# A hybrid decoder block on eight cores: the last query weights beside the ring, eight row buffers instead of ten, the expert query computed transposed, and the first eight expert indices taken from an 8x8 corner

## The chip, the cores and the metric

The kernel runs on the eight cores of one Trainium2 chip. Each core computes every eighth token (128 of 1024) of the output; nothing is exchanged between cores. The metric is the device time in microseconds of the slowest core. TensorE (PE) multiplies, VectorE (DVE) and ScalarE (ACT) work elementwise, GpSimd (POOL) issues the indirect gathers, SyncE (SP) issues the direct loads.

## The reference, cut to what matters

A block of two sub-layers: attention (stick-breaking heads and sparse heads), then a PEER layer. The change lies in the second. For each token, 8 heads pick 16 of 16384 experts each, by two lists of 128 keys whose sums are ranked, and each picked expert is a row of two 1024-vectors.

```python
def peer_ffn(h, w_query, sub_keys, expert_in, expert_out):
    q = (xt @ w_query).reshape(n_tok, PEER_HEADS, 2, PEER_QDIM // 2)
    s = jnp.einsum('nhpd,hpkd->nhpk', q, sub_keys).astype(jnp.float32)
    sv, si = lax.top_k(s, PEER_TOPK)
    cand = (sv[:, :, 0, :, None] + sv[:, :, 1, None, :]).reshape(n_tok, PEER_HEADS, PEER_TOPK * PEER_TOPK)
    cid = (si[:, :, 0, :, None] * PEER_NKEYS + si[:, :, 1, None, :]).reshape(n_tok, PEER_HEADS, PEER_TOPK * PEER_TOPK)
    top_s, top_p = lax.top_k(cand, PEER_TOPK)
    eid = jnp.take_along_axis(cid, top_p, axis=-1)
    g = jax.nn.softmax(top_s, axis=-1)
...
        a = jnp.einsum('cd,chkd->chk', xc, expert_in[ec])
        act = gc.astype(xc.dtype) * jax.nn.gelu(a, approximate=False)
        return jnp.einsum('chk,chkd->cd', act, expert_out[ec])
```

(128 tokens a core, 8 heads, 16 picks: 128 picks a token, and 128 gathers of 128 rows a core. PEER_QDIM is 256, everything is float32.)

## The kernel before, in words

Every engine has one program, written out in order; engines wait for each other by named semaphores. Up to about 342 us the kernel projects, attends and selects keys. Then come the up projections (line 555), the output projection (579), the residual and the second norm (lines 1067 to 1083), and the transposes of the normalised tokens h2 (595).

Weights arrive in chunks of 128x4096 f32 (2.1 MB) in a ring of three buffers, on SyncE's queue. A chunk is loaded once the chunk three places before it has been used (chunk_done). The query weights are chunks 17 to 20; chunk 20 shares its buffer with chunk 17 and goes out when the second query product is done.

The expert stage has eight rounds, one a head (c = 0 to 7):
- scores(c) on TensorE: the query product (line 609, h2T stationary, 256 columns of weights moving, eight steps), its result copied by ScalarE (828), two transposes (called from 614, shown at line 309), a second copy (832), the product with the keys (619), a third copy (834).
- route(c) on VectorE: best16 finds the 16 best of each of the two lists in five steps (lines 1095 to 1103), then the 16x16 sums (1132), their best eight and where they are (1136, 1137), the rest of the sixteen (1140 to 1142), and pick_rows, which turns places into expert indices eid (1113 to 1123). In round 0 pick_rows runs twice, first for eight picks, so that gathers can start.
- GpSimd issues the 128 gathers (line 1230), row j into rows[j % ROWBUFS]. It waits for the index, and from row ROWBUFS on for y_done, the product of row j - ROWBUFS.
- For each row j, VectorE takes the dot product with h2 (line 1170), ScalarE the GELU (842), VectorE makes a scaled identity (1162, always after the dot product of row j + 1), and TensorE multiplies it with the second half of the row into the result (631).

scores(0) and scores(1) run ahead of the rows. After dot product 16c + 3 VectorE runs route(c + 1), and TensorE scores(c + 2) at the same place. The row buffers lie in the rooms of the attention: four in h_room, five in kv_room, one in ada_room. After the last row come the norm, the residual and the store.

Of the kernel before, what the change touches and what calls it, by code (L numbers as in the profile page):

```python
# [10 lines left out]
ALU = mybir.AluOpType  # L11
# [4 lines left out]
P = 128  # L16
D = 1024
# [26 lines left out]
ROWBUFS = 10  # L44
# [14 lines left out]
SUM_EARLY = 12  # L59
ADA_DVE = 6  # L60
# [51 lines left out]
def hybrid_block(nc, I, out):  # L112
# [78 lines left out]
    q_peer, qT_peer = (work[:, n * HALF:n * HALF + 2 * HPC * P] for n in range(2))  # L191
# [26 lines left out]
    cand = route_tile(HPC * PK * PK).rearrange("p (h a b) -> p h a b", h=HPC, a=PK)  # L218
# [34 lines left out]
    with stack, nc.Block() as block:  # L253
# [3 lines left out]
        def _(sp):  # L257
# [37 lines left out]
            for n in range(4):  # L295
                chunk(C_QUERY + n, I["w_query"][n])
# [9 lines left out]
        def _(pe):  # L306
# [282 lines left out]
            sum_parts(3, 2)  # L589

# [8 lines left out]
            def scores(c):  # L599

                n, at = divmod(c * QC, HALF)
                ring_wait(pe, C_QUERY + n)
                w = ring[(C_QUERY + n) % RING][:].rearrange("p (k f) -> p k f", k=KC)
                if c:
                    pe.wait_ge(sem("qp_ready"), c)
# [34 lines left out]
        def _(act):  # L640
# [182 lines left out]
            def keep_scores(c):  # L823

                act.wait_ge(sem("qp_done"), c + 1)
                if c:
                    act.wait_ge(sem("qpT_done"), c)
                act.copy(q_peer, ps[:, 4, 0:2 * HPC * P]).then_inc(sem("qp_ready"), 1)
                act.wait_ge(sem("qpT_done"), c + 1)
                if c:  # L830
                    act.wait_ge(sem("s_done"), c)
                act.copy(qT_peer, ps[:, 5, 0:2 * HPC * P]).then_inc(sem("qpT_ready"), 1)
# [20 lines left out]
        def _(dve):  # L853
# [237 lines left out]
            def best16(n, src, other, v, ix):  # L1091
                for step in range(5):
# [14 lines left out]
            square = [P, HPC, PK, PK]  # L1107

            def pick_rows(c, first, n):

                at = slice(first, first + n)
                box = [P, HPC, n, PK]
                order.mark(dve.tensor_scalar(part_v[:, 0, :, at], topp_v[:, :, at], 4, None, ALU.logical_shift_right))
                order(dve.tensor_scalar(part_v[:, 1, :, at], topp_v[:, :, at], 15, None, ALU.bitwise_and))
                order(dve.tensor_copy(partf[:, :, :, at], part_v[:, :, :, at]))
                for b, dst in ((0, e1), (1, e2)):

                    order(dve.tensor_tensor(hot[:, :, at, :], partf[:, b, :, at].unsqueeze(3).broadcast_to(box),
                                            consts["iota16"].unsqueeze(1).unsqueeze(1).broadcast_to(box), ALU.is_equal))
                    order(dve.tensor_tensor(hot[:, :, at, :], hot[:, :, at, :],  # L1120
                                            idxf[:, :, b, :].unsqueeze(2).broadcast_to(box), ALU.mult))
                    order(dve.tensor_reduce(dst[:, :, at], hot[:, :, at, :], AX.X, ALU.add))
# [3 lines left out]
            def route(c):  # L1126

                dve.wait_ge(sem("s_ready"), c + 1)
                best16(2 * HPC, lambda r: s_all[:, c, r, :], lambda r: r_work[:, r, :], lambda r: val[:, r // 2, r % 2, :],
                       lambda r: idx_v[:, r // 2, r % 2, :])  # L1130
                order(dve.tensor_copy(idxf, idx_v))
                order(dve.tensor_tensor(cand, val[:, :, 0, :].unsqueeze(3).broadcast_to(square),
                                        val[:, :, 1, :].unsqueeze(2).broadcast_to(square), ALU.add))
                grid = cand[:, 0].rearrange("p a b -> p (a b)")
                rest = c_work[:, 0, :]
                order(dve.max(topv[:, 0, 0:8], grid))
                order(dve.max_index(topp_v[:, 0, 0:8], topv[:, 0, 0:8], grid))
                if c == 0:
                    pick_rows(c, 0, PK // 2)
# [6 lines left out]
                if c == 0:  # L1146
                    pick_rows(c, PK // 2, PK // 2)
                else:
                    pick_rows(c, 0, PK)
# [155 lines left out]
```

## Time and profile before

| | |
|---|---|
| median of 3 runs | 820.96 us (819.32 to 846.48) |
| the profiled execution | 817.5 us |
| its span, slowest core (core 0) | 815.7 us |
| spans of the eight cores | 810.9 to 815.7 us |
| PE busy | 646.2 us, 79% |
| DVE busy | 510.5 us, 63% |
| ACT busy | 167.3 us, 21% |
| POOL busy | 180.6 us, 22% |
| moved by DMA | 206.08 MB, mean 253 GB/s |

Each of the 40 slices of the page is 20.4 us long. A slice's digit is a busy share in tenths, and a matmul's end is modelled, so a high PE digit doesn't say that the array works at its peak. In the rows further down, "POOL DMA_INDIRECT" is the making of one gather's descriptors; the transfer follows it. "[12.64 <-PE ps L631]" behind a row means that the engine stood idle for 12.64 us before it, and that TensorE's work of line 631 ended that.

### The profile page before, as it was taken

What the parts mean: (1) busy time and instruction counts of PE and PEld (TensorE: products, weight loads), DVE (VectorE), ACT (ScalarE), POOL (GpSimd) and SP (SyncE); (2) the same over time, 40 slices, a digit from 0 to 9 for tenths busy, and PEclk for the clock granted to TensorE, in tenths of its full rate; (3) what the DMA queues carried; (4) which work ended last, traced back from release to release, by engine and by line L of the source; (5) the groups of instructions that cost most, each with busy time, mean ns of one, the idle gap of its engine ahead of it and who ended that gap; (6) DMA issues with size and microseconds to landing.
All of it is one profiled execution on the core that took longest, in us unless ns stands there. A gap on an engine that the chain in (4) does not pass through costs nothing.

```text
span 815.7 us, 6358 instructions; the slowest of 8 cores (810.9 to 815.7 us)
## 1 busy us (share of the span) xinstructions
PE 646.2 (79%) x2052; PEld 329.1 (40%) x2052; DVE 510.5 (63%) x1083; ACT 167.3 (21%) x401; POOL 180.6 (22%) x167
## 2 busy tenths in 40 slices
PE   3889998999999899998268677696776977639565
PEld 2835753444444577644133232333323333213121
DVE  5735657999990674423576584856747657485444
ACT  3036504010021355303120020200202002010002
POOL 1000100000000123000425425254242543415410
PEclk9589999999999799999779989999899998979999
DMA  8999572218901502155699999999999999999993
GB/s 231 321 332 337 206 264 94 104 59 298 327 10 52 184 24 78 53 206 206 225 335 335 339 335 332 329 341 337 339 333 330 336 337 330 336 339 334 334 339 123
DMA packets 28403, 206.08 MB, mean 253 GB/s; under 512 B 3665, under 2 KB 3665, under 8 KB 6865
## 3 DMA queue, kind: packets, MB, share of 16 engines
q0 software_dynamic: 21312, 153.63, 55.5%
q1 hardware_dynamic: 7056, 52.04, 19.3%
q8 instruction: 16, 0.26, 0.1%
q14 instruction: 17, 0.14, 0.1%
q10 hardware_dynamic: 2, 0.02, 0.0%
HBM read 205.14 MB, written 0.52 MB: 252 GB/s over the span
## 4 chain that ended last, share of the span: by engine, by line
PE 50%; DMA 28%; DVE 11%; issue 4%; SPq 2%; ACT 2%; POOL 1%; DVEq 0%; ACTq 0%; POOLq 0%
PE ps L631 12%; DMA kv_room<-in_experts,eid 11%; DMA h_room<-in_experts,eid 7%; PE ps L374 7%; PE ps L468 7%; DMA ada_room<-in_experts,eid 6%; PE ps L343 4%; PE ps L398 4%; DMA ring<-in_w_qsa 2%; SPq L277 2%; PE ps L505 2%; DMA ring<-in_w_ada_cols 2%; PE ps L555 2%; PE ps L579 2%; PE ps L522 2%
## 5 line engine op out<-in xcount | busy, mean ns | idle before, releaser
L631 PE MATMUL ps<-kv_room,h_room 128*128 128x512 f32 x256 | 125.4, 629 | 47.2 <-DVE h_room L1162 47.2
L631 PE MATMUL ps<-h_room 128*128 128x512 f32 x208 | 107.8, 655 | 59.6 <-DVE h_room L1162 59.6
L1170 DVE CUSTOM_DVE_ANT_0 sig<-kv_room,later 128x1024 f32<-128x1024 f32 x64 | 78.3, 1224 | 67.2 <-DMA kv_room<-in_experts,eid 67.1
L1170 DVE CUSTOM_DVE_ANT_0 sig<-h_room,later 128x1024 f32<-128x1024 f32 x52 | 63.7, 1225 | 64.1 <-DMA h_room<-in_experts,eid 64.0
L1230 POOL DMA_INDIRECT kv_room<-in_experts,eid x64 | 77.9, 1217 | 94.9 <-PE ps L631 90.0
L631 PEld LDWEIGHTS ps<-kv_room,h_room 128*128 128x128 f32 x256 | 48.1, 199 | 123.3 <-DVE h_room L1162 75.5
L1230 POOL DMA_INDIRECT h_room<-in_experts,eid x52 | 62.2, 1196 | 157.5 <-PE ps L631 99.0
L631 PEld LDWEIGHTS ps<-h_room 128*128 128x128 f32 x208 | 40.2, 206 | 124.0 <-DVE h_room L1162 86.5
L842 ACT ACTIVATE h_room<-h_room 128x1 f32<-128x1 f32 x128 | 26.0, 203 | 308.5 <-DVE h_room L1170 308.5
L1187 POOL DMA_DIRECT2D ada_room<-in_w_ada_rest x16 | 9.0, 565 | 222.1 <-DVE ada_row L948 156.3
L374 PE MATMUL ps<-h_room,ring 128*128 128x512 f32 x128 | 55.5, 594 | 1.3 <-ACT kv_room L700 0.8
L948 DVE SCALAR_TENSOR_TENSOR ada_row<-ada_room,small_sb,ada_row 128x512 f32<-128x512 f32 x64 | 49.5, 774 | 9.9 <-DMA ada_room<-in_w_ada_rest 7.6
L468 PE MATMUL ps<-ring,h_room 128*128 128x512 f32 x128 | 55.4, 593 | 0.0
L343 PE MATMUL ps<-ring,h_room 128*128 128x512 f32 x112 | 50.9, 614 | 3.9 <-DMA ring<-in_w_qix 2.6
L1162 DVE TENSOR_SCALAR h_room<-consts_sb,h_room 128x128 f32<-128x128 f32 x128 | 43.9, 343 | 0.1
L631 PE MATMUL ps<-ada_room,h_room 128*128 128x512 f32 x48 | 27.0, 690 | 18.9 <-DVE h_room L1162 18.8
L1000 DVE MAX8 small_sb<-work 128x8 f32<-128x1024 f32 x32 | 39.3, 1228 | 1.1
L1001 DVE MATCH_REPLACE8 work<-small_sb,work 128x1024 f32<-128x1024 f32 x32 | 38.7, 1208 | 0.0
L374 PEld LDWEIGHTS ps<-h_room,ring 128*128 128x128 f32 x128 | 24.2, 190 | 31.7 <-issue 29.7
L468 PEld LDWEIGHTS ps<-ring,h_room 128*128 128x128 f32 x128 | 24.2, 190 | 30.2 <-issue 30.1
L398 PE MATMUL ps<-ring,h_room 128*128 128x320 f32 x128 | 35.2, 433 | 0.0
L343 PEld LDWEIGHTS ps<-ring,h_room 128*128 128x128 f32 x112 | 21.8, 197 | 31.4 <-issue 26.7
(202 smaller groups left out, 790.1 us busy)
## 6 DMA issues: line engine op xcount, KB each, us to landing
ada_room<-in_w_ada_rest POOLq DMA_DIRECT2D x16, 1024.0 KB, 5.8
ring<-in_w_gate SPq DMA_DIRECT2D x4, 2048.0 KB, 9.2
ring<-in_w_query SPq DMA_DIRECT2D x4, 2048.0 KB, 9.4
ring<-in_w_ada_cols SPq DMA_DIRECT2D x3, 2048.0 KB, 16.8
h_room<-in_xT SPq DMA_DIRECT2D x16, 256.0 KB, 18.7
ring<-in_w_up SPq DMA_DIRECT2D x2, 2048.0 KB, 15.6
ring<-in_w_out SPq DMA_DIRECT2D x2, 2048.0 KB, 8.6
ada_room<-in_w_ada_cols SPq DMA_DIRECT2D x2, 1024.0 KB, 28.6
```

The costliest lines, as they stand in the source:

```text
L343: last = pe.matmul(bank(dst_bank), h_own(k), w[:, k, :], start=(k == 0), stop=(k == KC - 1))
L374: last = pe.matmul(bank(KSB_BANK[j] + half), w[:, k, j * P:(j + 1) * P], hT[:, k, half * HALF:(half + 1) * HALF], start=(k == 0), stop=(k ...
L398: last = pe.matmul(ps[:, SMALL_BANK[t % 3], 0:SMALL], hT[:, k, t * P:(t + 1) * P], w_s[:, k, :], start=(k == 0), stop=(k == KC - 1))
L468: last = pe.matmul(bank(4 + t % 4), hT[:, k, t * P:(t + 1) * P], w[:, k, :], start=(k == 0), stop=(k == KC - 1))
L631: last = pe.matmul(bank(half), diag[j % DIAGS], rows[j % ROWBUFS][:, D + half * HALF:D + (half + 1) * HALF], start=(j == 0), stop=(j == NP ...
L842: act.activation(gelus[:, j:j + 1], dots[:, j:j + 1], ACT.Gelu).then_inc(sem("gelu_done"), 1)
L948: ins = dve.scalar_tensor_tensor(block_cols, w, silu_c[:, j % 2 * 4 + k:j % 2 * 4 + k + 1], block_cols, ALU.mult, ALU.add)
L1000: order(dve.max(top8, work[:]))
L1001: order(dve.match_replace(work[:], top8, work[:], TAKEN))
L1162: dve.tensor_scalar(diag[j % DIAGS], ident, gelus[:, j:j + 1], gates[:, j:j + 1], ALU.mult, ALU.mult).then_inc(sem("diag_done"), 1)
L1170: dve.tensor_tensor_reduce(prod[j % 2], rows[j % ROWBUFS][:, 0:D], h2, 1.0, 0.0, ALU.mult, ALU.add, dots[:, j:j + 1]).then_inc(sem("dot_do ...
L1230: pool.indirect_dma_start(rows[j % ROWBUFS], None, I["experts"], bass.IndirectOffsetOnAxis(ap=eid[:, j:j + 1], axis=0)).then_inc(sem(f"row ...
```

## The change

Five edits, and nothing else in the program.

1. ROWBUFS goes from 10 to 8. The two buffers given up are at kv(8 * D) and kv(10 * D).
2. The last query chunk has a place of its own there, last_query. SyncE issues it right behind the first query chunk, after a wait for the attention's last sa_done; the ring then carries three query chunks.
3. scores(c) makes the query product with the weights stationary and h2T moving, per 128 query columns, so it comes out transposed. ScalarE's copy of the plain product and the two transposes are gone.
4. Round 0 takes its first eight picks after two of best16's five steps, from the 8x8 sums of the best eight of each list; best16's other steps and the 16x16 sums follow. The other rounds do what they did, in the same order.
5. IDLE_PRODUCTS = 2: ahead of its wait for h2, TensorE multiplies the identity twice with constants into a bank that nothing reads before it is overwritten.

```diff
-ROWBUFS = 10
+ROWBUFS = 8
...
-    rows = [hr(u * 2 * D, 2 * D) for u in range(4)] + [kv(u * 2 * D, 2 * D) for u in (0, 1, 2, 4, 5)] + [ada_room[:, 0:2 * D]]
+    rows = [hr(u * 2 * D, 2 * D) for u in range(4)] + [kv(u * 2 * D, 2 * D) for u in range(3)] + [ada_room[:, 0:2 * D]]
+    last_query = kv(8 * D, CHUNK)
...
-            for n in range(4):
+            chunk(C_QUERY, I["w_query"][0])
+            sp.wait_ge(sem("sa_done"), NT)
+            sp.dma_start(last_query, I["w_query"][3]).then_inc(sem("last_query_in"), 16)
+            for n in range(1, 3):
                 chunk(C_QUERY + n, I["w_query"][n])
...
+            for _ in range(IDLE_PRODUCTS):
+                pe.matmul(bank(7), ident, consts_sb[:, 0:HALF], start=True, stop=True)
...
-                for k in range(KC):
-                    if c == 0 and k % 4 == 0:
-                        pe.wait_ge(sem("h2T_ready"), k // 4 + 1)
-                    last = pe.matmul(ps[:, 4, 0:QC], h2T[:, k, :], w[:, k, at:at + QC], start=(k == 0), stop=(k == KC - 1))
-                last.then_inc(sem("qp_done"), 1)
-                pe.wait_ge(sem("qp_ready"), c + 1)
                 if c:
                     pe.wait_ge(sem("qpT_ready"), c)
-                transpose4(5, q_peer, 2 * HPC).then_inc(sem("qpT_done"), 1)
+                for r in range(2 * HPC):
+                    for k in range(KC):
+                        if c == 0 and r == 0 and k % 4 == 0:
+                            pe.wait_ge(sem("h2T_ready"), k // 4 + 1)
+                        last = pe.matmul(ps[:, 4, r * P:(r + 1) * P], w[:, k, at + r * P:at + (r + 1) * P], h2T[:, k, :],
+                                         start=(k == 0), stop=(k == KC - 1))
+                last.then_inc(sem("qp_done"), 1)
...
-                act.copy(q_peer, ps[:, 4, 0:2 * HPC * P]).then_inc(sem("qp_ready"), 1)
-                act.wait_ge(sem("qpT_done"), c + 1)
-                if c:
                     act.wait_ge(sem("s_done"), c)
-                act.copy(qT_peer, ps[:, 5, 0:2 * HPC * P]).then_inc(sem("qpT_ready"), 1)
+                act.copy(qT_peer, ps[:, 4, 0:2 * HPC * P]).then_inc(sem("qpT_ready"), 1)
...
+            def best_pairs(width):
+
+                order(dve.tensor_copy(idxf[:, :, :, 0:width], idx_v[:, :, :, 0:width]))
+                box = [P, HPC, width, width]
+                grid = cand_room[:, 0:HPC * width * width].rearrange("p (h a b) -> p h a b", h=HPC, a=width)
+                order(dve.tensor_tensor(grid, val[:, :, 0, 0:width].unsqueeze(3).broadcast_to(box),
+                                        val[:, :, 1, 0:width].unsqueeze(2).broadcast_to(box), ALU.add))
+                flat = cand_room[:, 0:width * width]
+                order(dve.max(topv[:, 0, 0:8], flat))
+                order(dve.max_index(topp_v[:, 0, 0:8], topv[:, 0, 0:8], flat))
+                return flat
...
+                best16(*lists, range(2))
+                if c == 0:
+                    best_pairs(PK // 2)
+                    pick_rows(c, 0, PK // 2, PK // 2)
+                best16(*lists, range(2, 5))
+                grid = best_pairs(PK)
```

How the instructions stand on three engines, from the programs as built (line numbers of before and of the changed kernel differ).

SyncE's loads ahead of the expert stage; ring0 to ring2 are the three ring buffers. Before:

```order
L268 DMA ring0<-in_w_out 128x4096
L268 DMA ring1<-in_w_out 128x4096
L268 DMA ring2<-in_w_query 128x4096
L268 DMA ring0<-in_w_query 128x4096
L268 DMA ring1<-in_w_query 128x4096
L268 DMA ring2<-in_w_query 128x4096
```

The changed kernel:

```order
L270 DMA ring0<-in_w_out 128x4096
L270 DMA ring1<-in_w_out 128x4096
L270 DMA ring2<-in_w_query 128x4096
L299 DMA kv_room<-in_w_query 128x4096
L270 DMA ring0<-in_w_query 128x4096
L270 DMA ring1<-in_w_query 128x4096
```

The last chunk moved from behind the other three to second place, and from ring2 into kv_room.

TensorE from the last conditioning product to the first key product; causal holds h2T here, kv_room the keys, work the copied query. Before:

```order
L546 MATMUL ps<-ada_row,consts_sb 128x512 x4
L595 MATMUL ps<-consts_sb,later 128x128 x8
L609 MATMUL ps<-ring2,causal 128x256 x8
L309 MATMUL ps<-consts_sb,work 128x128 x2
L619 MATMUL ps<-kv_room,work 128x128 x2
```

The changed kernel:

```order
L551 MATMUL ps<-ada_row,consts_sb 128x512 x4
L596 MATMUL ps<-consts_sb 128x512 x2
L602 MATMUL ps<-consts_sb,later 128x128 x8
L620 MATMUL ps<-causal,ring2 128x128 x16
L627 MATMUL ps<-kv_room,work 128x128 x2
```

Two products are added ahead of the transposes of h2, the query product has twice as many of half the width, and the transposes behind it are gone. (A float32 product is two instructions in the trace, a transpose one.)

VectorE in round 0, from the first maxima to the first eight indices. Before:

```order
L1095 MAX q_room<-ada_room 128x8 x2
L1097 MAX_INDEX idx<-q_room,ada_room 128x8 x2
L1099 MATCH_REPLACE q_room<-q_room,ada_room 128x128 x2
L1101 MAX q_room<-q_room 128x8 x2
L1103 MAX_INDEX idx<-q_room 128x8 x2
L1131 CAST q_room<-idx 128x32
L1132 TENSOR_TENSOR q_room<-q_room 128x256
L1136 MAX q_room<-q_room 128x8
L1137 MAX_INDEX topp<-q_room 128x8
```

The changed kernel:

```order
L1099 MAX q_room<-ada_room 128x8 x2
L1101 MAX_INDEX idx<-q_room,ada_room 128x8 x2
L1130 CAST q_room<-idx 128x2x8
L1133 TENSOR_TENSOR q_room<-q_room 128x64
L1136 MAX q_room<-q_room 128x8
L1137 MAX_INDEX topp<-q_room 128x8
L1115 TENSOR_SCALAR part<-topp 128x8
L1116 TENSOR_SCALAR part<-topp 128x8
L1117 CAST q_room<-part 128x2x8
L1120 TENSOR_TENSOR q_room<-q_room,consts_sb 128x8x8
L1122 TENSOR_TENSOR q_room<-q_room 128x8x8
```

Three steps of best16 no longer stand ahead of the first indices, and the sums are 64 instead of 256; the last five rows shown are pick_rows, which in before follows line 1137 on 128 elements.

## Rows read from the trace of the kernel before

**Rows 1.** The cores: span, and mean granted TensorE clock.

```profile
core 0: 815.7 us, clock 0.932
core 6: 814.8 us, clock 0.952
```

**Rows 2.** Windows of core 0: stretch, its length, busy us by engine, PEclk, DMA share, GB/s.

```profile
core 0: us, PE busy (x) PEld busy (x) DVE busy (x) ACT busy (x) POOL busy (x), PEclk, DMA share, GB/s
358.00:384.00 26.00, 23.62 (x71) 11.79 (x70) 9.32 (x12) 6.75 (x18) 0.00 (x0) 1.00 0.75 261
384.00:392.00 8.00, 6.56 (x32) 4.83 (x30) 3.57 (x19) 1.49 (x4) 0.00 (x0) 1.00 0.00 0
392.00:400.00 8.00, 0.74 (x5) 0.52 (x4) 7.21 (x32) 2.24 (x4) 3.34 (x4) 0.81 0.81 274
400.00:800.00 400.00, 277.49 (x628) 117.47 (x628) 250.95 (x656) 51.53 (x164) 151.38 (x125) 0.92 0.99 335
```

**Rows 3.** Chain that ended last, core 0, 380 to 397: start, length, what.

```profile
381.85 3.71 PE ps L609 x16
...
385.64 0.38 ACT work L828
...
386.54 0.38 ACT work L832
...
386.96 0.73 PE ps L619 x4
...
389.37 0.62 DVE q_room L1099 x3
...
391.19 0.19 DVE q_room L1131
391.41 0.43 DVE q_room L1132
...
393.35 0.30 DVE q_room L1118
...
395.74 0.99 POOL h_room L1230
```

**Rows 4.** Timeline of SyncE, core 0: start, length, and what.

```profile
358.43 33.06 SPq L268 DMA_DIRECT2D ring<-in_w_query  x4
```

**Rows 5.** The same chain, at the attention's last value product.

```profile
342.58 1.89 PE ps L522 x16
```

**Rows 6.** Timeline of core 0, first dot product.

```profile
404.42 1.23 DVE L1170 CUSTOM_DVE_ANT_0 sig<-h_room,later 128x1024 f32<-128x1024 f32 x1 [4.33 <-DMA h_room<-in_experts,eid]
```

**Rows 7.** Timeline of core 4, first gather and first dot product.

```profile
396.55 1.00 POOL L1230 DMA_INDIRECT h_room<-in_experts,eid  x1 [57.66 <-DVE eid L1123]
...
404.00 1.23 DVE L1170 CUSTOM_DVE_ANT_0 sig<-h_room,later 128x1024 f32<-128x1024 f32 x1 [3.10 <-DMA h_room<-in_experts,eid]
```

**Rows 8.** Timeline of TensorE, core 0, around the transposes of h2.

```profile
374.56 3.60 PE L546 MATMUL ps<-ada_row,consts_sb 128*128 128x512 f32 x8
380.43 1.31 PE L595 MATMUL ps<-consts_sb,later 128*128 128x128 f32 x8 [2.27 <-DVE later L1083]
```

**Rows 9.** The same, core 1.

```profile
378.22 1.84 PE L595 MATMUL ps<-consts_sb,later 128*128 128x128 f32 x8 [2.27 <-DVE later L1083]
379.97 4.60 PE L609 MATMUL ps<-ring,causal 128*128 128x256 f32 x16
```

**Rows 10.** A window of core 1.

```profile
376.00:378.00 2.00, 0.00 (x0) 0.00 (x0) 1.47 (x3) 1.23 (x5) 0.00 (x0) 1.00 0.96 410
```

**Rows 11.** Timeline of core 0: gathers and dot products around two selections.

```profile
468.44 0.94 POOL L1230 DMA_INDIRECT kv_room<-in_experts,eid  x1 [1.77 <-PE ps L631]
...
482.02 0.94 POOL L1230 DMA_INDIRECT ada_room<-in_experts,eid  x1 [12.64 <-PE ps L631]
...
486.57 1.23 DVE L1170 CUSTOM_DVE_ANT_0 sig<-kv_room,later 128x1024 f32<-128x1024 f32 x1 [1.61 <-DMA kv_room<-in_experts,eid]
...
489.50 1.23 DVE L1170 CUSTOM_DVE_ANT_0 sig<-kv_room,later 128x1024 f32<-128x1024 f32 x1 [1.44 <-DMA kv_room<-in_experts,eid]
...
735.37 1.78 POOL L1230 DMA_INDIRECT ada_room<-in_experts,eid  x1 [12.50 <-PE ps L631]
...
741.83 1.23 DVE L1170 CUSTOM_DVE_ANT_0 sig<-kv_room,later 128x1024 f32<-128x1024 f32 x1 [1.41 <-DMA kv_room<-in_experts,eid]
```

More of the change, by code:

```diff
@@ L59 @@
 SUM_EARLY = 12
+IDLE_PRODUCTS = 2
 ADA_DVE = 6
@@ L190, in hybrid_block @@
     h2T = causal[:].rearrange("p (k t) -> p k t", k=KC)
-    q_peer, qT_peer = (work[:, n * HALF:n * HALF + 2 * HPC * P] for n in range(2))
+    qT_peer = work[:, 0:2 * HPC * P]
     prod = [sig[:, u * D:(u + 1) * D] for u in range(2)]
@@ L217, in hybrid_block @@
     r_work = route_tile(2 * HPC * NK).rearrange("p (r k) -> p r k", r=2 * HPC)
-    cand = route_tile(HPC * PK * PK).rearrange("p (h a b) -> p h a b", h=HPC, a=PK)
+    cand_room = route_tile(HPC * PK * PK)
     c_work = route_tile(HPC * PK * PK).rearrange("p (h c) -> p h c", h=HPC)
@@ L601, in scores @@
                 n, at = divmod(c * QC, HALF)
-                ring_wait(pe, C_QUERY + n)
-                w = ring[(C_QUERY + n) % RING][:].rearrange("p (k f) -> p k f", k=KC)
-                if c:
-                    pe.wait_ge(sem("qp_ready"), c)
-                for k in range(KC):
-                    if c == 0 and k % 4 == 0:
-                        pe.wait_ge(sem("h2T_ready"), k // 4 + 1)
-                    last = pe.matmul(ps[:, 4, 0:QC], h2T[:, k, :], w[:, k, at:at + QC], start=(k == 0), stop=(k == KC - 1))
-                last.then_inc(sem("qp_done"), 1)
-                pe.wait_ge(sem("qp_ready"), c + 1)
+                if n < 3:
+                    ring_wait(pe, C_QUERY + n)
+                else:
+                    pe.wait_ge(sem("last_query_in"), 16)
+                w = (ring[(C_QUERY + n) % RING] if n < 3 else last_query)[:, 0:CHUNK].rearrange("p (k f) -> p k f", k=KC)
                 if c:
                     pe.wait_ge(sem("qpT_ready"), c)
-                transpose4(5, q_peer, 2 * HPC).then_inc(sem("qpT_done"), 1)
+                for r in range(2 * HPC):
[5 more added lines that the diff above has]
+                last.then_inc(sem("qp_done"), 1)
                 pe.wait_ge(sem("qpT_ready"), c + 1)
@@ L1088, in _, with best16 @@
             dve.wait_ge(sem("ada_row_ready"), 3)
-            def best16(n, src, other, v, ix):
-                for step in range(5):
+            def best16(n, src, other, v, ix, steps):
+                for step in steps:
                     for r in range(n):
@@ L1105, in best16, with pick_rows @@
                     order.wait()
[L1107 to L1114, printed above, removed]
+            def pick_rows(c, first, n, width):
+                at, sub = slice(first, first + n), slice(0, width)
+                box = [P, HPC, n, width]
+                order.mark(dve.tensor_scalar(part_v[:, 0, :, at], topp_v[:, :, at], width.bit_length() - 1, None, ALU.logical_shift_right))
+                order(dve.tensor_scalar(part_v[:, 1, :, at], topp_v[:, :, at], width - 1, None, ALU.bitwise_and))
@@ L1122, in pick_rows @@
-                    order(dve.tensor_reduce(dst[:, :, at], hot[:, :, at, :], AX.X, ALU.add))
+                    order(dve.tensor_tensor(hot[:, :, at, sub], partf[:, b, :, at].unsqueeze(3).broadcast_to(box),
+                                            consts["iota16"][:, sub].unsqueeze(1).unsqueeze(1).broadcast_to(box), ALU.is_equal))
+                    order(dve.tensor_tensor(hot[:, :, at, sub], hot[:, :, at, sub],
+                                            idxf[:, :, b, sub].unsqueeze(2).broadcast_to(box), ALU.mult))
@@ L1126, in route @@
             def route(c):
+                lists = (2 * HPC, lambda r: s_all[:, c, r, :], lambda r: r_work[:, r, :], lambda r: val[:, r // 2, r % 2, :],
+                         lambda r: idx_v[:, r // 2, r % 2, :])
                 dve.wait_ge(sem("s_ready"), c + 1)
-                best16(2 * HPC, lambda r: s_all[:, c, r, :], lambda r: r_work[:, r, :], lambda r: val[:, r // 2, r % 2, :],
-                       lambda r: idx_v[:, r // 2, r % 2, :])
-                order(dve.tensor_copy(idxf, idx_v))
@@ L1135, in route @@
                 rest = c_work[:, 0, :]
[L1136 to L1139, printed above, removed]
                 order(dve.match_replace(rest, topv[:, 0, 0:8], grid, TAKEN))
@@ L1146, in route @@
                 if c == 0:
-                    pick_rows(c, PK // 2, PK // 2)
+                    pick_rows(c, PK // 2, PK // 2, PK)
                 else:
-                    pick_rows(c, 0, PK)
+                    pick_rows(c, 0, PK, PK)
                 picks = slice(c * HPC * PK, (c + 1) * HPC * PK)
```

10 lines of the change are left out of this document (1 added, 9 removed).

## The prediction

> **What bounds the kernel now.** I read the table of cores first. The spans are 815.7 us on core 0 and 814.8 on core 6 [rows 1]; core 0's is the one the page shows, and the run took 817.5, so 1.8 lie outside the span. The windows of core 0 come next [rows 2]: from 400 to 800 us its DMA engines are busy for 0.99 of the time and move 335 GB/s, while TensorE is busy for 277 of 400 us and VectorE for 251. Half of the kernel is one stage, the 128 gathers of 128 rows of 8 KB (134 MB), and it is bound by the transfers: 134.2 MB at 335 GB/s are 401 us, 3.13 us a gather. In 384 to 392 us the same engines move nothing at all. So three things can move the end: when the first gather starts, what else has to be moved behind that moment, and whether the transfer queue ever runs empty.
>
> When it starts is set by a chain [rows 3]: the query product of head pair 0 (3.71 us), its copy by ScalarE at 385.64, two transposes, a second copy at 386.54, the product with the keys, then VectorE's selection, and GpSimd's first gather at 395.74. What else is moved is one piece: SyncE's fourth load of query weights (2.1 MB, 128x4096 f32) goes out 33.06 us after 358.43, at 391.49 [rows 4]; it can't go sooner, since its ring buffer is freed by the second query product. The window 392 to 400 moves 8 x 274 = 2.19 MB, which is this load [rows 2].
>
> **Query transposed at once.** The product is made with the weights as the stationary side, so it comes out transposed. Sixteen 256-column matmul instructions become thirty-two of 128 columns, as many columns in all. The nearest row at the full clock is the attention's sixteen of 128 columns in 1.89 us [rows 5], so thirty-two are 3.78 against 3.71: I take 0.07 as nothing. If an instruction of 128 columns costs what the keys' product does, four in 0.73, it would be 5.84, 2.1 lost; but that group has its fill and drain in every four, so I keep it as the far bound. The copy from 385.64 and the transposes go, up to the copy at 386.54: **0.90 us** earlier. The same is saved in each later round, but there it lies under VectorE's selection and is worth nothing.
>
> **First eight picks from the 8x8 corner.** Of round 0's selection, removed ahead of the first indices are the steps from 389.37 to 391.19, that is 1.82 us [rows 3]. Then come the cast, the sum, the maximum and its index, on 8x8 instead of 16x16, and six operations of pick_rows on 64 elements instead of 128. The 256-element sum takes 0.43 and a 128-element one 0.30 [rows 3], so 64 elements are about 0.23: 0.2 less in each of the first three large ones, 0.07 in each of the six, 1.0 in all. Floor: nothing below 128 elements gets cheaper, then 0.5. I take **2.8 us**, between 2.3 and 3.0. What is left over (steps 3 to 5 and the full 16x16 grid) is done before row 0 can be used: VectorE waits 4.33 us for row 0, until 404.42 [rows 6], so it was free at 400.1; it will be free 0.9 earlier for the shorter chain and some 0.5 later for the corner (0.9 more in its own steps, 0.4 less in pick_rows), at 399.7, while row 0, 3.7 to 4.9 earlier than 404.42, lands at 399.5 to 400.7. If that cover were gone, only rows 8 and on would be late, and they need a released buffer anyway.
>
> **Last query weights beside the ring.** The load is issued behind the first query load at about 358.8, into a part of the attention's room that is free once the last sa_values are done, at 344.47 [rows 5]; queued behind it on SyncE are the loads of chunks 18 and 19, of which 18 is first needed by the third query product, after three rows. From 358 to 384 core 0 moves 261 GB/s at a share of 0.75 [rows 2]; 2.1 MB more is 6.3 us at 335 GB/s, and the free quarter of 26 us is 6.5, with 8 idle us behind it. So it fits ahead of the gathers. What the edit gives is only what the old load held up: on core 0 the first gather goes out at 395.74 and its row is used at 404.42, 8.68 later [rows 3, 6]; on core 4, 396.55 and 404.00, 7.45 [rows 7]. The difference, **1.2 us**, is my term; nothing is the floor. Not 6.3, because most of the load was moved while the gathers were not ready.
>
> **Two idle products.** On core 0 TensorE rests 2.27 us ahead of the transposes of h2 and keeps 1.00 of its clock: 1.31 and then 3.71 us [rows 3, 8]. On core 1 the same rest is followed by 1.84 and 4.60 us: 1.4 us longer in those two rows, by a lower clock [rows 9]. Four instructions of 512 columns, half of the eight in 3.60 us, fill 1.8 of the 2.27 us and should keep it up; a gain of 1.2 to 1.4 on such cores. The cores that end last, 0 and 6, had no such loss, so **0** in the sum. Its cover is thin: 0.5 us, and past that it delays the transposes by the excess.
>
> **Eight row buffers.** Here the change can lose. A gather waits until the product ROWBUFS rows before it is done. VectorE's selection for the next round stands between two rows, and stops releases: on core 0 gathers go out at 468.44 and then, 12.64 us idle, at 482.02 [rows 11]. That one is for row 29; rows 26, 27 and 28 are still to land, and VectorE waits for the first two until 486.57 and 489.50. With eight buffers the gather issued at 482.02 is the one for row 27. It has 7.48 us until the moment at which row 27 is there today. In the last round it is 735.37 to 741.83, 6.46 us [rows 11]. The nearest rows for a gather into an empty queue are the first ones, 7.45 on core 4 and 8.68 on core 0 with the query load ahead of it [rows 6, 7]. So the queue is drained to the last row in each of seven rounds: by core 4's row nothing is lost until the last, 1.0 there; by core 0's it is 1.2 a round, 2.2 in the last, 9.4 in all. No query load will stand ahead, so I take core 4's end and 0.15 to 0.2 a round for the spread of the sixteen engines: **2 us**, with 0 and 9.4 as ends.
>
> By the Trainium skill's page "DMA: Bandwidth & Descriptors", section "Anatomy of one DMA — SWDGE (gpsimd) path", a transfer issued by GpSimd costs a fixed 2.0 us and its bytes at 436 GB/s; for 1 MiB that is an estimate of 4.4 us. By this rule the drained queue would never show, and the sum would lose its last term. The trace has 7.45 at the least, with all cores loading, so the rows decide.
>
> **Sum**, against the profiled 817.5: - 0.9 - 2.8 - 1.2 + 2.0 = 814.6, that is 2.9 us or 0.35% less. The median of the runs shown is 820.96, 3.5 above the profiled one; the same step from there is 818.
>
> **The rivals.**
> A, no price for the buffers (23 in 100). The rows that speak for it: 7.48 us left against 7.45 needed, and the sixteen engines move 335 GB/s with all cores loading, where windows with few loads had 410 on core 1 [rows 10]; so a core that pauses may catch up when others pause. Against it: 6.46 at the end. Time 820.96 - 4.9 = 816.
> B, slower than before (17 in 100): the drained queue costs more than 4.9 / 7 = 0.7 us a round. At core 0's 8.68 it loses 9.4: 820.96 - 4.9 + 9.4 = 825.5. Against it: that row has the query load in it.
> C, the change doesn't do what it says (5 in 100): the first gather isn't earlier, since thirty-two stationary loads cost 2.1 us more or the idle products run over, and the selection gives 2.3: 820.96 - 0.9 - 2.3 + 2.1 = 820, more with the price of the buffers.
> The forecast has 55 in 100.
>
> **How the numbers follow.** About 2% is what a measurement of this kernel can tell from no change: 804.5 and 837.4. Faster than that needs 16 us, where all terms give 5.4 at the most: 2 in 100. Slower needs 21 us, 3 us or a whole gather lost in each round: 3 in 100. The rest, 95, is within. The range goes from A with the best of each term and a run at the lower edge of those shown (820.96 - 5.1 and 1.6 less, 814, and 2 more for a start that moves other cores too) to B: 812 to 825.
>
> **What would show it.** The first gather at about 392 on core 0, 3.7 earlier, and the fourth query load before 372. Between query product and key product only one copy. No core below full clock in the transposes of h2. From 400 to 780 the DMA share still 0.98 or more: where it falls to 0.95, B is right. After each round's selection VectorE's second or third wait for a row longer than today's 1.4 us. The forecast is wrong if the first gather isn't 3 us earlier, or if the stretch from the first gather to the end (815.7 - 395.74 = 420 on core 0) grows by more than 3 us.

## The result, and the profile after

| | before | changed |
|---|---|---|
| median of 10 runs each | 844.26 us (819.32 to 848.07) | 829.02 us (815.55 to 880.79) |
| undisturbed runs among them | 819.32, 820.96, 821.47 | 815.55, 815.93, 816.26, 816.40, 818.28 |
| ratio of these | | 0.995 (0.993 to 0.997, 95% interval) |

In seven of these ten runs of the kernel before and five of the changed one some cores end some 20 us or more late (in the recorded trace of the changed kernel cores 2, 3, 6 and 7, which begin the transposes of h2 at 405 to 408 us where the others begin them at 378 to 380; the cause is not known), so the comparisons here use the other, undisturbed runs and cores. By the ratio the change is worth 4.1 us of 820.96 (2.1 to 6.0): faster, by less than 2%. The forecast was 2.9 us.

The rows below are of the same kernel run again (e1_after, 812.49 us). The experiments ran on two chips: e7, e9, e11 and e12 on one where the kernel before takes 829.0 us, and e1 and all others on one where it takes 813.9. First two of its cores and, with the columns of [rows 2], the windows of core 3:

```profile
core 3: 809.3 us, clock 0.933
...
core 6: 810.6 us, clock 0.927
```

```profile
358.00:384.00 26.00, 25.34 (x90) 13.33 (x89) 8.42 (x11) 6.25 (x18) 0.00 (x0) 1.00 0.96 312
384.00:392.00 8.00, 5.29 (x43) 4.71 (x41) 5.42 (x31) 1.49 (x4) 0.99 (x1) 1.00 0.17 72
392.00:400.00 8.00, 0.00 (x0) 0.00 (x0) 7.19 (x27) 1.62 (x3) 6.37 (x7) 0.57 0.80 242
400.00:795.00 395.00, 277.80 (x713) 120.88 (x714) 250.39 (x655) 49.37 (x159) 147.14 (x121) 0.93 0.99 333
```

The free quarter of 358 to 384 is filled (0.96 for 0.75, 312 GB/s for 261), and the gather stage runs as before, 0.99 busy and 333 GB/s for 335 [rows 2]. SyncE's issues show the moved load, second of the four, at 357.43, and none in the gather stage:

```profile
357.06 0.33 SPq L270 DMA_DIRECT2D ring<-in_w_query  x1
357.43 0.44 SPq L299 DMA_DIRECT2D kv_room<-in_w_query  x1
366.52 7.19 SPq L270 DMA_DIRECT2D ring<-in_w_query  x2
```

The chain of core 3, which answers to [rows 3]:

```profile
379.06 0.66 PE ps L602 x4
...
380.48 3.82 PE ps L620 x32
...
384.38 0.38 ACT work L836
...
384.81 0.73 PE ps L627 x4
...
386.03 0.50 DVE q_room L1099 x2
...
387.42 0.24 DVE q_room L1133
...
387.68 0.24 DVE q_room L1136
...
387.94 0.31 DVE topp L1137 x2
...
390.75 0.99 POOL h_room L1242
```

Three distances are taken from it and used below. The first is from the transposes of h2 to the first maxima: 386.03 - 379.06 = 6.97 us. The second is from there to the first gather: 390.75 - 386.03 = 4.72. Before, on core 0, they were 388.18 - 380.43 = 7.75 and 395.74 - 388.18 = 7.56, by [rows 3, 8] and this row of the same chain:

```profile
388.18 0.50 DVE q_room L1095 x2
```

Both are the same on every core of a kernel to 0.02 us, but for the cores of before whose clock fell. The third, the stretch from the first gather to the end of the span, is 411.3 to 418.6 over the eight cores here.

TensorE ahead of the transposes, with the idle products (line 596), and what the rest is now (compare [rows 8, 9]):

```profile
373.19 3.60 PE L551 MATMUL ps<-ada_row,consts_sb 128*128 128x512 f32 x8
376.63 1.88 PE L596 MATMUL ps<-consts_sb 128*128 128x512 f32 x4
379.06 1.31 PE L602 MATMUL ps<-consts_sb,later 128*128 128x128 f32 x8 [0.55 <-DVE later L1087]
```

The first dot product, and then the selection of round 1 (row 27 is the gather of 476.43; compare [rows 11]):

```profile
398.61 1.22 DVE L1182 CUSTOM_DVE_ANT_0 sig<-h_room,later 128x1024 f32<-128x1024 f32 x1
```

```profile
462.87 0.94 POOL L1242 DMA_INDIRECT h_room<-in_experts,eid  x1 [1.77 <-PE ps L639]
...
476.43 0.94 POOL L1242 DMA_INDIRECT h_room<-in_experts,eid  x1 [12.63 <-PE ps L639]
...
480.20 1.22 DVE L1182 CUSTOM_DVE_ANT_0 sig<-h_room,later 128x1024 f32<-128x1024 f32 x1 [0.70 <-DMA h_room<-in_experts,eid]
...
484.25 1.23 DVE L1182 CUSTOM_DVE_ANT_0 sig<-h_room,later 128x1024 f32<-128x1024 f32 x1 [2.56 <-DMA h_room<-in_experts,eid]
```

Row 0 is used 7.86 us after its gather's issue without a wait: VectorE came straight from the rest of its selection, so the row may have landed sooner. Row 27 is used 7.82 us after its issue, with a wait of 2.56 us where [rows 11] have 1.44.

### The profile page after: what moved, and what is told of

It is laid out like the page before. It is cut to its first block, busy times and chain, and to the rows that moved or that the text cites. A ratio compares the mean times of both kernels' runs of the same rounds, so it can differ in the third digit from the quotient of the medians.

```text
span 840.9 us, 6574 instructions; the slowest of 8 cores (802.9 to 840.9 us)
## 1 busy us (share of the span) xinstructions
PE 672.3 (80%) x2168; PEld 344.6 (41%) x2168; DVE 512.4 (61%) x1088; ACT 164.3 (20%) x393; POOL 178.5 (21%) x167
## 4 chain that ended last, share of the span: by engine, by line
PE 50%; DMA 30%; DVE 11%; issue 5%; ACT 2%; SPq 1%; POOL 0%; DVEq 0%; POOLq 0%; ACTq 0%
DMA h_room<-in_experts,eid 17%; PE ps L639 9%; PE ps L379 8%; PE ps L473 7%; PE ps L348 6%; DMA kv_room<-in_experts,eid 6%; PE ps L403 5%; DMA ada_room<-in_experts,eid 4%; DMA ada_room<-in_w_ada_cols 4%; PE ps L510 2%; PE ps L560 2%; PE ps L584 2%; PE ps L527 2%; PE ps L427 1%; PE ps L481 1%
## 5 line engine op out<-in xcount | busy, mean ns | idle before, releaser
L639 PE MATMUL ps<-h_room 128*128 128x512 f32 x256 | 137.2, 672 | 91.0 <-DVE h_room L1174 91.0
L1182 DVE CUSTOM_DVE_ANT_0 sig<-h_room,later 128x1024 f32<-128x1024 f32 x64 | 78.5, 1226 | 82.3 <-DMA h_room<-in_experts,eid 82.2
L639 PE MATMUL ps<-kv_room,h_room 128*128 128x512 f32 x192 | 93.7, 624 | 32.3 <-DVE h_room L1174 32.3
L1242 POOL DMA_INDIRECT h_room<-in_experts,eid x64 | 72.1, 1127 | 219.0 <-PE ps L639 164.3
L639 PEld LDWEIGHTS ps<-h_room 128*128 128x128 f32 x256 | 49.6, 208 | 168.0 <-DVE h_room L1174 124.5
L1182 DVE CUSTOM_DVE_ANT_0 sig<-kv_room,later 128x1024 f32<-128x1024 f32 x48 | 58.7, 1223 | 50.6 <-DMA kv_room<-in_experts,eid 50.4
L639 PEld LDWEIGHTS ps<-kv_room,h_room 128*128 128x128 f32 x192 | 36.8, 203 | 92.7 <-DVE h_room L1174 54.6
L1242 POOL DMA_INDIRECT kv_room<-in_experts,eid x48 | 61.0, 1271 | 60.5 <-PE ps L639 58.6
L379 PE MATMUL ps<-h_room,ring 128*128 128x512 f32 x128 | 67.8, 701 | 1.2 <-ACT kv_room L708 0.8
L348 PE MATMUL ps<-ring,h_room 128*128 128x512 f32 x112 | 57.5, 680 | 2.4 <-ACT h_room L678 2.4
L473 PE MATMUL ps<-ring,h_room 128*128 128x512 f32 x128 | 55.4, 593 | 0.0
(203 smaller groups left out, 810.2 us busy)
```

The costliest lines, as they stand in the source:

```text
L348: last = pe.matmul(bank(dst_bank), h_own(k), w[:, k, :], start=(k == 0), stop=(k == KC - 1))
L379: last = pe.matmul(bank(KSB_BANK[j] + half), w[:, k, j * P:(j + 1) * P], hT[:, k, half * HALF:(half + 1) * HALF], start=(k == 0), stop=(k ...
L473: last = pe.matmul(bank(4 + t % 4), hT[:, k, t * P:(t + 1) * P], w[:, k, :], start=(k == 0), stop=(k == KC - 1))
L639: last = pe.matmul(bank(half), diag[j % DIAGS], rows[j % ROWBUFS][:, D + half * HALF:D + (half + 1) * HALF], start=(j == 0), stop=(j == NP ...
L1182: dve.tensor_tensor_reduce(prod[j % 2], rows[j % ROWBUFS][:, 0:D], h2, 1.0, 0.0, ALU.mult, ALU.add, dots[:, j:j + 1]).then_inc(sem("dot_do ...
L1242: pool.indirect_dma_start(rows[j % ROWBUFS], None, I["experts"], bass.IndirectOffsetOnAxis(ap=eid[:, j:j + 1], axis=0)).then_inc(sem(f"row ...
```

## The experiments

The question was where the 4.1 us come from, and what eight buffers cost. Theory A: they cost nothing. Theory B: they cost the 2 us of the forecast or more.

### The changed kernel again (e1_after)

> The changed kernel again, for a profile next to the others. Both theories: 4 us faster than before (ratio 0.995), the first gather at 391 to 392 us on a core that ends last. Theory A (eight buffers cost nothing): from the first gather to the end 418 to 420 us, as before. Theory B (they cost 2 us or more, and the start gained more than I summed): 421 us or more.

Measured: ratio 0.9969 (0.9945 to 0.9993), seven undisturbed runs from 810.2 to 813.6. That is 2.5 us of 813.9 (0.6 to 4.5), less than the 4 us that both theories had. First gather to end is 411.3 to 418.6 us, mean 414.3, below what either theory had said. The stretch differs between chips, so it is compared only between runs on one chip, and the first gather's moment only by its two distances.

The time is that of the slowest core, and the slowest core gained less than the others. Over the undisturbed runs on this chip, five of before and seven of the changed kernel, the mean span of all eight cores fell from 809.7 to 805.4 us, by 4.4, and the span of the slowest core from 812.6 to 810.2, by 2.4. The next section has what the runs show of this.

### Eight buffers alone (e2_eight_only, e12_eight_again)

```diff
-ROWBUFS = 10
+ROWBUFS = 8
...
-    rows = [...] + [kv(u * 2 * D, 2 * D) for u in (0, 1, 2, 4, 5)] + [...]
+    rows = [...] + [kv(u * 2 * D, 2 * D) for u in range(3)] + [...]
```

> Before with eight row buffers instead of ten and nothing else. Theory A: no difference, within 1 us; from the first gather to the end 418 to 420 us. Theory B: 2 to 9 us slower, 421 us or more from the first gather to the end.

> Before with eight buffers and nothing else, timed closer: its first time was one undisturbed run of 816.7. Theory A: ratio to before 0.998 to 1.002. Theory B: 1.0025 or more, 2 us.

Measured: the first had one undisturbed run, 816.71 against five of before from 813.3 to 816.8, which tells nothing below 2 us. Its trace has first gather to end 413.3 to 420.0, mean 416.6. The second has nine undisturbed runs against ten: ratio 1.0006 (0.9994 to 1.0019), that is 0.5 us of 829 (-0.5 to 1.6). Theory A holds, and 2 us lie outside the interval.

One thing does change with eight buffers: the cores end further apart. Over these nine and ten runs the mean span of the cores is 820.3 us with eight and 821.0 with ten, but the slowest core ends 7.5 us behind that mean with eight and 6.1 with ten. On the chip of e1 this distance is 4.8 in the changed kernel, 2.8 in the kernel before and 3.1 in the changed kernel with ten buffers (e3, one run).

The traces show where: in each of the pairs of cores 0 and 1, 2 and 3, 4 and 5, 6 and 7 the stretches of the two differ by 2.5 to 3.9 us in e2 and 1.6 to 4.8 in e12, and with ten buffers by 0.5 to 1.4 in the traces of before and e11 and by 0.1 to 2.2 in e3. In e2 the shorter one is that of the core whose first gather goes out first, in all four pairs, and so it is in the changed kernel (3.3 to 5.4 us). So eight buffers cost the average core nothing, and may cost the slowest about 1 us, which the interval allows. Why the first of a pair gets ahead was not tested.

### The kernel before, for its trace (e11_before_again)

> The kernel before, for a trace on the chip of the other runs. All theories: first maxima 7.75 us after the transposes of h2 begin, or 9.00 on cores whose clock falls; first gather 7.56 after them. Theory A (the ten buffers were worth nothing): from the first gather to the end as with eight alone, 413 to 420 us, mean 416.6. Theory B: 2 us or more below that mean.

This run is from the chip of e12, not from that of e1. Measured: first gather to end 413.7 to 416.5, mean 415.1; with eight buffers on this chip (e12) 411.0 to 420.4, mean 415.7. The first gather comes 7.55 us after the first maxima; these come 7.75 after the transposes on two cores and 8.94 to 9.44 on the six whose clock fell.

### Ten buffers in the changed kernel (e3_ten_in_ring)

```diff
+    rows += [ring[C_QUERY % RING][:, u * 2 * D:(u + 1) * 2 * D] for u in range(2)]
...
+                if j == 8:
+                    pool.wait_ge(sem("qp_done"), 2)
```

(and ROWBUFS = 10)

> The changed kernel with ten row buffers: the two more lie in the ring buffer of the first query chunk, which is free after the second query product. Theory A: as the changed kernel, within 1 us. Theory B: 2 us or more faster than the changed kernel, since the price of eight buffers is gone and the rest of the change stays.

Measured: one undisturbed run, 809.52, beside 812.49 for the changed kernel in its profiled run; a single run can't tell 3 us, since the changed kernel's own go from 810.2 to 813.6. The traces can: first gather to end 412.7 to 417.1, mean 414.8, against 414.3 with eight. Nothing is gained on the average core, which is theory A. DMA share of core 6 from 400 to 780 us 0.99, 336 GB/s.

### Six and seven buffers (e4_six, e4b_seven)

```diff
-ROWBUFS = 8
+ROWBUFS = 6
```

> The changed kernel with six row buffers. With eight, two rows more are under way at the moment the releases start again; with six the queue is empty for a part of each of the seven selections. Both theories: slower. Theory A (the queue still holds about one row, 3.1 us, when the first gather after a selection is issued, and six buffers hold two rows or 6.3 us less): about 5 us lost a round, 30 to 35 us in all, 846 to 851 us. Theory B (it is empty already with eight): 6.3 us a round, 44 us in all, 860 us.

Measured: 852.85 us in the one undisturbed run, spans 832.4 to 851.0, 40 us over the changed kernel. That is 5.8 a round, between the 5 of theory A and the 6.3 of theory B. The selection of round 1 on core 5:

```profile
468.09 0.94 POOL L1242 DMA_INDIRECT h_room<-in_experts,eid  x1 [1.77 <-PE ps L639]
...
481.31 1.01 POOL L1242 DMA_INDIRECT h_room<-in_experts,eid  x1 [12.28 <-PE ps L639]
...
488.23 1.23 DVE L1182 CUSTOM_DVE_ANT_0 sig<-h_room,later 128x1024 f32<-128x1024 f32 x1 [5.05 <-DMA h_room<-in_experts,eid]
```

The row asked for at 481.31 is used 6.92 us later, and VectorE waits 5.05 us for it. On core 0 the same gather goes out at 479.37 and its row is used 5.52 us later. With the columns of [rows 2], core 5, two microseconds of this selection and then the stage:

```profile
480.00:482.00 2.00, 2.00 (x5) 0.86 (x4) 2.00 (x7) 0.41 (x2) 0.69 (x1) 0.87 0.01 4
410.00:780.00 370.00, 246.55 (x635) 106.10 (x636) 219.21 (x592) 45.21 (x137) 120.14 (x105) 0.92 0.88 296
```

The queue is empty here: from 480 to 482 us the engines move next to nothing, and over the stage their share is 0.88 instead of 0.99. With eight buffers the lowest such window of the same selection on core 3 (e1_after) is this one:

```profile
478.00:480.00 2.00, 2.00 (x5) 0.76 (x4) 1.45 (x3) 0.20 (x1) 0.68 (x1) 0.91 0.86 225
```

The share stays at 0.86 there, and the lowest such window of any core in this selection has 0.81 (core 5), so with eight buffers the queue does not run empty.

> The changed kernel with seven row buffers. With eight, 1.1 rows (3.4 us) are under way on the average when the first gather after a selection is issued, and an issue takes 1.7 to 2.8 us to its first transfer; so seven leave 0.1 row or 0.3 us, and 1.4 to 2.5 us are lost in each of seven selections: 10 to 18 us over the changed kernel. With six it was 38. Theory B (eight are already short): 20 us or more.

Measured: one run, with four undisturbed cores, 2, 3, 6 and 7. On these first gather to end is 422.5 to 438.9, mean 431.3, so 8 to 25 us, 17 in the mean, over the 414.3 with eight. Core 3, 828.6 us:

```profile
410.00:780.00 370.00, 255.22 (x658) 111.31 (x657) 227.34 (x607) 46.25 (x143) 127.83 (x111) 0.92 0.92 312
```

The share is 0.92. So 10, 8, 7 and 6 buffers give about 0, 0, 17 and 40 us in the mean of the cores: eight is the last number before the cliff, not a number with room. (Seven and six rest on one run each.)

### The last query weights back in the ring (e8_query_in_ring)

```diff
-            chunk(C_QUERY, I["w_query"][0])
-            sp.wait_ge(sem("sa_done"), NT)
-            sp.dma_start(last_query, I["w_query"][3]).then_inc(sem("last_query_in"), 16)
-            for n in range(1, 3):
+            for n in range(4):
                 chunk(C_QUERY + n, I["w_query"][n])
```

> The changed kernel with the last query weights loaded into the ring as before, after the second query product; eight buffers stay. Theory A (the load held up only what it overlapped): the first dot product comes 8.0 to 9 us after the first gather's issue instead of 7.9, the end 0 to 1.2 us later than the changed kernel. The load now goes out at 386 and the first gather at 391, closer together than before. Theory D (the gathers wait for all of it): the first dot product 10 us or more after the issue, and 3 us or more lost.

Measured: no undisturbed time. In the trace the first dot product comes 9.2 to 12.6 us after the first gather's issue, 1.4 to 4.8 later than 7.86. The load goes out later than the 386 expected: on core 2 it and the gather go out 1.3 us apart (358.13 + 32.39 = 390.52 is the end of its issue):

```profile
358.13 32.39 SPq L270 DMA_DIRECT2D ring<-in_w_query  x4
```

```profile
391.82 1.00 POOL L1236 DMA_INDIRECT h_room<-in_experts,eid  x1 [52.90 <-DVE eid L1119]
...
404.17 1.23 DVE L1176 CUSTOM_DVE_ANT_0 sig<-h_room,later 128x1024 f32<-128x1024 f32 x1 [4.53 <-DMA h_room<-in_experts,eid]
```

First gather to end on the four undisturbed cores, 2 to 5, is 415.0 to 421.1, mean 418.0. That is 3.7 over the eight cores of the changed kernel's trace and 2.8 over the same four of it. The result is nearer to theory D. In the kernel before the load went out at 391.49 and the first gather at 395.74 [rows 3, 4], 4.2 us behind it; here the gather follows after 1.3 us, so more of the load is still to be moved when it goes out.

### The changed kernel without idle products (e6_no_idle)

```diff
-IDLE_PRODUCTS = 2
+IDLE_PRODUCTS = 0
```

> The changed kernel without the two idle products. Theory E (they hold the clock over the rest ahead of the transposes): on some cores, not on all, the granted clock falls there, and on these the first maxima come 8.0 to 8.2 us after the transposes begin instead of 6.97. Rival F (they do nothing, the shorter query product holds the clock): 6.97 on every core.

Measured: on cores 0, 1, 2, 4 and 7 the first maxima come 8.10 to 8.19 us after the transposes, on 3, 5 and 6 6.97. Core 2, with the window of 8 us from its transposes on (columns of [rows 2]), and then core 6:

```profile
377.22 1.93 PE L602 MATMUL ps<-consts_sb,later 128*128 128x128 f32 x8 [2.27 <-DVE later L1087]
379.06 4.60 PE L620 MATMUL ps<-causal,ring 128*128 128x128 f32 x32
...
377.22:385.22 8.00, 7.48 (x49) 7.01 (x50) 1.83 (x2) 1.83 (x4) 0.00 (x0) 0.79 0.62 208
```

```profile
376.47 1.31 PE L602 MATMUL ps<-consts_sb,later 128*128 128x128 f32 x8 [2.27 <-DVE later L1087]
377.89 3.81 PE L620 MATMUL ps<-causal,ring 128*128 128x128 f32 x32
...
376.47:384.47 8.00, 7.37 (x60) 6.74 (x61) 2.83 (x8) 1.92 (x4) 0.00 (x0) 1.00 0.65 214
```

This is theory E. The same rest of 2.27 us costs 1.1 to 1.2 us or nothing, as the core loses its clock or not: its mean granted clock is 0.79 over 8 us on core 2 and 1.00 on core 6. In the runs that have the products, which leave a rest of 0.57 us or less, no core lost its clock there.

### The query product plain again (e9_query_plain)

```diff
-                for r in range(2 * HPC):
-                    for k in range(KC):
...
+                for k in range(KC):
...
+                transpose4(5, q_peer, 2 * HPC).then_inc(sem("qpT_done"), 1)
```

(and ScalarE's two copies)

> The changed kernel with the query product made plain, copied, transposed and copied again, as before; everything else as changed. By my sum the first maxima come 0.9 later than in the changed kernel, 7.87; by the two traces, 7.75, 0.78 later, since the thirty-two narrow instructions take 0.1 longer than the sixteen wide ones. First gather 4.72 after them. The idle products should keep the clock, so no core shows 9.0.

Measured: 7.75 to 7.76 on all cores, first gather 4.72 after. The chain of core 4:

```profile
386.25 3.71 PE ps L619 x16
...
390.04 0.38 ACT work L836
...
390.46 0.45 PE ps L314 x2
...
390.94 0.38 ACT work L840
```

Copy and transposes are 390.94 - 390.04 = 0.90, as said, and the thirty-two narrow instructions take 0.11 of it back (3.82 for 3.71). What is left is 7.75 - 6.97 = 0.78.

### The corner undone (e7_no_corner)

```diff
-                if c == 0:
-                    best_pairs(PK // 2)
-                    pick_rows(c, 0, PK // 2, PK // 2)
                 best16(*lists, range(2, 5))
                 grid = best_pairs(PK)
+                if c == 0:
+                    pick_rows(c, 0, PK // 2, PK)
```

> The changed kernel, but round 0 takes its first eight picks from the 16x16 sums after all five steps, as before. All theories: first maxima 6.97 us after the transposes begin, as in the changed kernel. By my sum the first gather comes 2.8 later than there, 7.5 after the maxima instead of 4.72; rival (the 64-element operations were no cheaper than the large ones): 6.5.

Measured: 7.55 instead of 4.72 on all cores, 2.83. This run also shows a gather into engines that had been quiet, with no load ahead and with VectorE waiting for it. Core 4, and then core 5:

```profile
399.19 0.99 POOL L1241 DMA_INDIRECT h_room<-in_experts,eid  x1 [55.74 <-DVE eid L1125]
...
404.79 1.23 DVE L1181 CUSTOM_DVE_ANT_0 sig<-h_room,later 128x1024 f32<-128x1024 f32 x1 [1.26 <-DMA h_room<-in_experts,eid]
```

```profile
399.95 0.99 POOL L1241 DMA_INDIRECT h_room<-in_experts,eid  x1 [55.74 <-DVE eid L1125]
...
406.99 1.22 DVE L1181 CUSTOM_DVE_ANT_0 sig<-h_room,later 128x1024 f32<-128x1024 f32 x1 [2.66 <-DMA h_room<-in_experts,eid]
```

From issue to use it is 5.60 us on core 4 and 7.04 on core 5. In each of the pairs 0 and 1, 2 and 3, 4 and 5, 6 and 7 the core whose gather went out first has 5.60 to 5.67, and the other 7.04 to 7.51. No run here tests why.

The stretch from the first gather to the end is 411.0 to 417.6, mean 414.2, here, and mean 415.7 in e12 on the same chip. Both have eight buffers and the first gather 7.55 us after the maxima; the load of the last query weights stands beside the gathers in e12 alone. So it costs about 1.5 us there. This is rough, since such means scatter by some 0.9 us between traces of one chip (414.3 to 415.2 in e1, e3, e6 and e10), and the two kernels also differ in how the query product is made.

### The first gather for the best pair alone (e10_first_pick)

```diff
                 order(dve.tensor_copy(idxf[:, :, :, 0:width], idx_v[:, :, :, 0:width]))
+                if first_pick:
+                    dve.scalar_tensor_tensor(eid[:, 0:1], idxf[:, 0, 0, 0:1], float(NK), idxf[:, 0, 1, 0:1],
+                                             ALU.mult, ALU.add).then_inc(sem("eid_ready"), 1)
...
-                    best_pairs(PK // 2)
-                    pick_rows(c, 0, PK // 2, PK // 2)
+                    best_pairs(PK // 2, first_pick=True)
+                    pick_rows(c, 1, PK // 2 - 1, PK // 2)
```

> The changed kernel, and its first gather goes out for the best pair alone, which is always the first of each list, so its index is ready right after the lists' indices; picks 2 to 8 follow as in the changed kernel. In the traces the first maxima come 6.97 us after the transposes of h2 begin, and the first gather 4.72 us after those maxima. Both theories: that becomes 1.8 us, 2.9 less, and the second gather comes 0.3 later than the first does now. Theory A (the stage is bound by its transfers, so the end follows the start): 2.5 to 3 us faster than the changed kernel, ratio to before 0.991 to 0.993. Theory C (memory is shared by eight cores, and an earlier start of all only lengthens the stage): no difference from the changed kernel, ratio 0.995 to 0.997.

Measured: ratio to before 0.9929 (0.9901 to 0.9957), undisturbed runs 807.1 to 810.1, median 808.1 against 811.5 for the changed kernel (seven runs each, before at 812 to 818 in both sets). That is 3.4 us, theory A; of theory C's 0.995 to 0.997 the interval takes in only the lower end. None of its seven undisturbed runs is as slow as the fastest of the changed kernel's seven, and the mean span of all cores falls from 805.4 to 802.7. Core 3:

```profile
387.93 0.99 POOL L1245 DMA_INDIRECT h_room<-in_experts,eid  x1 [50.01 <-DVE eid L1132]
390.45 0.17 DVE L1125 SCALAR_TENSOR_TENSOR eid<-q_room 128x7 uint32<-128x7 f32 x1
390.89 0.96 POOL L1245 DMA_INDIRECT h_room<-in_experts,eid  x1 [1.97 <-DVE eid L1125]
```

The first gather comes 1.83 us after the first maxima instead of 4.72, the second 4.79. The dot products don't come earlier (398.75 on this core, where VectorE's selection ends), and the end does: what counts is when the transfers begin. The stretch from the first gather to the end is 415.2 in the mean, 0.9 more than in e1_after.

## Why the prediction was right or wrong

**What bounds it: right.** The end followed when the start of the transfers was moved (e10), and it came later when a load stood beside that start (e8) or when the queue ran empty (e4_six, e4b_seven). No other edit was seen to move the end of the average core while the DMA share stayed at 0.99.

**The range: wrong.** The stated 812 to 825 has "a run at the lower edge of those shown" for its lower end and rival B for its upper. Neither end allows for a run such as the 846.48, one of the three that the 820.96 came from. The measured median of all ten, 829.02, lies above the range. The five runs listed in the table lie in it, with a median of 816.26, 1.7 below the 818.

**The change in size: right direction, too small.** 2.9 us were forecast and 4.1 measured (2.1 to 6.0). The step that was mis-sized is "Eight row buffers ... 2 us". It measured 0.5 (-0.5 to 1.6). Its premise held: a gather behind the selection does land late. In the changed kernel row 27 is used 7.82 us after its issue, where 7.48 were left for it, and 4.05 us after row 26 instead of 2.93. What failed is the step from "the queue is drained to the last row" to a price: a row that lands late was counted as time lost. Row 26 was still being moved when the gather of row 27 went out, so the engines had work (on core 3 a share of 0.86 in the lowest window, 0.99 in the stage), and late is not idle. Time is lost when the engines have nothing to move, as with seven and six buffers. The 2 us had also been made up of a spread over the sixteen engines, for which no run shows a price; what the runs show in its place is the uneven pairs of cores.

Without this term the sum is 4.9, and rival A's 816 is the measured 816.3. That closeness is partly luck: on the chip of e1 the same change measured 2.5 us (0.6 to 4.5). Why the slowest core gains less there than the average core's 4.4 us is open; the uneven pairs with eight buffers are one difference that the runs show, and no run times it alone.

**Last query weights beside the ring: right for the kernel it was read from.** The forecast was 1.2 us, and e7 against e12 has about 1.5. It left out that the price depends on when the gathers begin. Once they begin 3.6 us sooner, leaving the load where it was costs 2.8 to 3.7 us in the stretch to the end (e8). The edits aren't additive: this one protects what the others gain. That this load fits into 358 to 384 was right, 0.96 of the engines' time.

**Query transposed at once: right,** 0.78 for 0.90; the 0.07 that was taken for nothing was 0.11.

**First eight picks: right,** 2.83 for 2.8. The 64-element operations take 0.23 to 0.24 as extrapolated, the maximum and its index 0.24 and 0.31.

**Idle products: right** in cause, and 1.1 to 1.2 us on the cores that lose their clock, where 1.2 to 1.4 were said. They stood at 0 in the sum because the two cores that ended last hadn't lost it; but which cores lose it changes from run to run (four of eight in the trace of before, one in e2, six in e11), so part of the measured gain may be theirs. That part wasn't timed alone and stays open.

**The rivals.** Rival B fell by e12, and rival C by the two distances.

The prediction set a rule aside: by the Trainium skill's page "DMA: Bandwidth & Descriptors", section "Anatomy of one DMA — SWDGE (gpsimd) path", a gather of 1 MiB is an estimate of 4.4 us. The trace of e7 agrees with it on the first core of each pair, where 5.60 us less 0.99 for making the descriptors is 4.6. On the second core it does not: 7.04 less 0.99 is 6.05. The prediction's own rows of 7.45 and more all had the query load ahead of them. Neither time decides the price of the buffers, since row 27 took 7.82 us and the average core's end did not move.

## What to carry to other kernels

In a stage that is bound by transfers, price a buffer by whether the engines that move data ever run out of work, not by how late a row lands: take what is still under way when the releases start again, and compare it with the time from a request to its first transfer. For seven buffers this gave 10 to 18 us ahead of the run, and 17 were measured. The number of buffers has a cliff here (0, 0, 17, 40 us for 10, 8, 7, 6), and runs on both sides find it. To shorten such a stage, let the first transfer go out as early as anything is known about it, if only one item, and keep everything else off the queue at that moment. And where the time is that of the slowest core, look at all cores: a mean that stands still can hide a slowest core that doesn't.

## What was not expected

A rest of the same length, 2.27 us, ahead of the same instructions, left the granted clock at 1.00 on some cores and took it to 0.79 or 0.80 over the next 8 us on others, in the same run (e6); which cores changed between runs.

The price of the load beside the gathers is no property of the load: with the first gather 3.6 us sooner it went from about 1.5 to about 3 us.

Two neighbouring cores that start the same gathers within 2 us of each other don't fare alike: the first one's row is there after 5.6 us and the second one's after 7.0 to 7.5 (e7).
